# Attention and spatial gating that leave their results as features: exponentials scaled before they are turned, values standing and mixing weights streaming

## The chip, the cores and the metric

One core of one Trainium2 chip. The metric is the device time of one execution in microseconds (us); the time of a kernel is the median of its runs. TensorE multiplies (the profile calls it PE, its weight loads PEld), VectorE is DVE, ScalarE ACT, GpSimd POOL, SyncE SP.

## The reference, cut to what matters

A first block of four layers on 512 tokens of width 1024 (gated linear attention GLA, spatial gating SGU, forget-gate attention FOX, GLA again), and a second block of two layers with 256 further context tokens: an even mixer (a delta-rule network GDN beside latent attention MLA), an odd one (neighbourhood attention NA beside grouped attention GQA), each with a feed-forward layer.

```python
def sgu_mixer(h, w_in, ln_g, ln_b, w_s, b_s, w_out):
    u, v, z = jnp.split(h @ w_in, 3, axis=-1)
    u = jax.nn.gelu(u)
    v = layer_norm(jax.nn.gelu(v), ln_g, ln_b)
    ...
    mixed = jnp.einsum('gts,bnsgd->bntgd', w_causal, vc) + b_s.T[None, None, :, :, None]
    sg = u * mixed.reshape(B, S, SGU_WIDTH)
    return (sg * jax.nn.silu(z)) @ w_out

def fox_mixer(h, w_in, b_f, g_q, g_k, w_out):
    ...
        s = s + F[:, :, lo:hi, None] - F[:, :, None, :hi]
        p = jax.nn.softmax(jnp.where(causal, s, -jnp.inf), axis=-1).astype(v.dtype)
        outs.append(jnp.einsum('bhqk,bhkd->bhqd', p, v[:, :, :hi]))
    ...
    return (o * jax.nn.silu(z)) @ w_out
```

MLA, GQA and NA are attentions of the same form; each mixer's result goes through an output matrix, is normalized, multiplied by a gate computed from the condition, and added to the residual.

## The kernel before, in words

The kernel is five hand-written engine programs. Each engine's order is the order of its code; `wait_ge` on another engine's counter holds an engine, and everything behind it on that engine, until a named step is done (`B`, `A`, `V`, `G` are the counters of PE, ACT, DVE, POOL). fp32 products are made of three products of high and low parts (`pe_product`, lines 400 to 402); ACT writes the high part (L349 for weights) and DVE the low part (L356). Weights come through a ring of four slots.

**Attention** (`pe_attention`, `act_attention`, `dve_attention`) runs over units, one unit being one head and 128 queries: FOX 4 tiles of queries x 16 heads, with 128, 256, 384 and 512 keys; MLA in two groups of 4 heads, 4 latent tiles with 768 keys and 2 context tiles with 256; GQA 4 tiles x 8 heads with 768 keys; NA 4 tiles x 8 heads with 512. That is 176 units, 88 pairs. An iteration of the loop takes a pair and does on PE, in this order: turn the exponentials of unit n-2 (`turned`, L902, one 128x128 transposition for each 128 keys), the scores of n and n+1 (L893), turn those of n-1, transpose an older output (`output`, L924), multiply the turned tiles with the values of n-2 and n-1 (`values`, L917). ACT copies the turned tile of the odd unit (of both where the scores are masked) back to SBUF (`probs`, L955), computes the exponentials of n and n+1 with their sums (L969, and the reading of the accumulator), and copies the output out (`out_copy`, L978). DVE copies the turned tile of the even unit (L1002) and inverts the sums (L1006), adds masks (L1464 in FOX, L2937 in NA), takes the maxima (L1023), and multiplies the transposed output, 128 queries x 64 columns, by the inverse of the sum (`done`, L1031). The values standing, the product comes out as features x queries; `output` turns it to queries x features, where the sum belongs to a partition. In FOX 7 iterations also carry a piece of the next modulation (`pe_chunk`, L558); in group 0 of MLA DVE does the gating of GDN's output beside (L2754, L2757).

**End of a mixer.** `to_feat` turns the result once more, to features x tokens: PE transposes (L710, 32 of 128x128, 48 in the even mixer), ACT copies the high part (L729), DVE makes the low part (L739). `dve_gate` (L747), `pe_gate` (L756, 16 matmuls that spread the gate, 32 in the even mixer) and `act_gate` (L765) follow, and `pe_end` multiplies with the output matrix and waits for the whole of `feat` first.

**SGU** keeps u, v and z as tokens x features. The mix is 32 matmuls of 128x256 (L1376), the mixing weights standing and the values streaming. POOL multiplies u and z (L1354, 4 of 128x1024, once all of z is there); DVE adds the bias and multiplies (L1441, 16 of 128x256).

## Time and profile before

| | |
|---|---|
| runs | 3508.07, 3514.5, 3508.91 us; median 3508.91 |
| profiled execution | 3506.47 us, its span 3504.7 us |
| busy, share of the span | PE 3195.7 us (91%), DVE 1706.0 (49%), ACT 1220.5 (35%), POOL 284.6 (8%) |
| FOX attention, 723 to 865 us | PE busy 124.27 of 142.00, granted clock 0.92 |
| MLA group 0, 1891 to 1962, and 1, 1992 to 2061 | 58.20 of 71.00 and 57.00 of 69.00, clock 0.98 and 1.00 |
| GQA, 2878 to 2985 | 83.83 of 107.00, clock 0.93 |
| NA, 2985 to 3054 | 56.83 of 69.00, clock 0.94 |
| SGU, 477 to 495 | 7.55 of 18.00, clock 0.80; DVE 14.80 |

"Busy" is the time in which an engine ran instructions; the idle time before an instruction is shown in brackets behind it with the engine, the tile and the line whose end it waited for. The granted clock is TensorE's, as a share of full speed. An x24 behind a line means that so many instructions stand in it, and the time before it is that of all together.

### The profile page before, as it was taken

The page shows a single profiled execution, that of the slowest core. Times are in us where ns is not written, and L with a number is a line of the kernel's source. Part 1 is how long each engine was busy: PE and PEld are TensorE (multiplying, and loading weights), DVE is VectorE, ACT ScalarE, POOL GpSimd, SP SyncE. Part 2 cuts the span into 40 slices and gives each one's busy share as a digit, 9 for nine tenths or more (in the row PEclk, how much of TensorE's full clock was granted, in tenths as well). Part 3 has the DMA queues.
Part 4 walks back from the last instruction along what each step waited for, and adds up shares of the span by engine and source line. Part 5 has one row for each costly group of instructions (what it writes and reads, how often), then busy time and mean ns, then how long its engine had stood idle before and what let it go on. Part 6 is the DMA issues. An engine that isn't in the chain of part 4 may idle for free.

```text
span 3504.7 us, 55559 instructions
## 1 busy us (share of the span) xinstructions
PE 3195.7 (91%) x23754; PEld 2597.7 (74%) x23754; DVE 1706.0 (49%) x2816; ACT 1220.5 (35%) x2195; POOL 284.6 (8%) x284
## 2 busy tenths in 40 slices
PE   6988988998999799899998789999999888889998
PEld 4767767755777687788886568888887775578886
DVE  3255435445433556667765545333334346644344
ACT  3325324346341465322224444211112425642221
POOL 0020010000002000133330000000000101000000
PEclk9999999989999999899998999999999989999999
DMA  5282222272224122132121001212121313013221
GB/s 203 92 299 88 96 97 73 99 282 77 74 81 168 59 71 75 55 109 76 63 71 41 25 1 45 74 64 72 49 72 52 92 50 72 1 44 113 96 97 72
DMA packets 164064, 301.32 MB, mean 86 GB/s; under 512 B 9606, under 2 KB 30919, under 8 KB 163561
## 3 DMA queue, kind: packets, MB, share of 16 engines
q1 hardware_dynamic: 148064, 278.71, 23.3%
q10 hardware_dynamic: 13641, 11.55, 1.0%
q0 software_dynamic: 2112, 7.50, 0.8%
q8 instruction: 187, 3.06, 0.4%
q14 instruction: 60, 0.49, 0.0%
HBM read 289.62 MB, written 6.76 MB: 85 GB/s over the span
## 4 chain that ended last, share of the span: by engine, by line
PE 76%; DVE 15%; ACT 6%; issue 1%; DMA 1%; POOL 0%; ACTq 0%; DVEq 0%; SPq 0%; POOLq 0%
PE psum L400 17%; PE psum L401 17%; PE psum L402 17%; PE psum L2278 5%; PE psum L893 4%; PE psum L917 3%; PE psum L902 3%; PE psum L558 2%; DVE weights_r L356 2%; DVE arena L816 1%; DVE x_lat L819 1%; PE psum L2342 1%; PE psum L2350 1%; DVE feat_r L739 1%; PE psum L756 1%
## 5 line engine op out<-in xcount | busy, mean ns | idle before, releaser
L356 DVE TENSOR_TENSOR weights_r<-weights,weights_r 128x2048 fp32r<-128x2048 f32 (+2 forms) x170 | 368.3, 2188 | 551.9 <-ACT weights_r L349 551.7
L400 PE MATMUL psum<-feat_r,weights_r 128*128 128x512 f32 (+1 forms) x1552 | 544.6, 351 | 14.7 <-DVE feat_r L697 12.4
L400 PE MATMUL psum<-weights_r,feat_r 128*128 128x512 f32 (+2 forms) x1344 | 531.5, 395 | 23.7 <-DVE feat_r L697 14.9
L401 PE MATMUL psum<-feat_r,weights_r 128*128 128x512 f32 (+1 forms) x1552 | 542.8, 350 | 0.0
L402 PE MATMUL psum<-feat_r,weights_r 128*128 128x512 f32 (+1 forms) x1552 | 542.0, 349 | 0.0
L402 PE MATMUL psum<-weights_r,feat_r 128*128 128x512 f32 (+2 forms) x1344 | 524.3, 390 | 0.0
L401 PE MATMUL psum<-weights_r,feat_r 128*128 128x512 f32 (+2 forms) x1344 | 524.3, 390 | 0.0
L349 ACT ACTIVATE weights_r<-weights 128x2048 fp32r<-128x2048 f32 (+2 forms) x170 | 306.5, 1825 | 600.9 <-DMA weights<-in_w_ffn_gate 224.9
L400 PEld LDWEIGHTS psum<-feat_r,weights_r 128*128 128x128 f32 x1552 | 296.1, 191 | 58.4 <-DVE feat_r L697 12.8
L402 PEld LDWEIGHTS psum<-feat_r,weights_r 128*128 128x128 f32 x1552 | 296.0, 191 | 37.9
L401 PEld LDWEIGHTS psum<-feat_r,weights_r 128*128 128x128 f32 x1552 | 296.1, 191 | 37.4
L400 PEld LDWEIGHTS psum<-weights_r,feat_r 128*128 128x128 f32 x1344 | 258.7, 192 | 75.6 <-DVE feat_r L697 15.8
L402 PEld LDWEIGHTS psum<-weights_r,feat_r 128*128 128x128 f32 x1344 | 257.6, 192 | 51.5
L401 PEld LDWEIGHTS psum<-weights_r,feat_r 128*128 128x128 f32 x1344 | 258.6, 192 | 49.0
L400 PE MATMUL psum<-weights_r,arena_r 128*128 128x512 f32 x440 | 173.5, 394 | 10.0 <-DVE arena L1834 6.2
L401 PE MATMUL psum<-weights_r,arena_r 128*128 128x512 f32 x440 | 172.1, 391 | 0.0
L402 PE MATMUL psum<-weights_r,arena_r 128*128 128x512 f32 x440 | 172.0, 391 | 0.0
L675 POOL CAST feat_r<-feat 128x512 fp32r<-128x512 f32 x76 | 49.1, 646 | 1393.5 <-ACT feat L667 1393.5
L1023 DVE TENSOR_REDUCE small<-psum 128x1 f32<-128x768 f32 (+4 forms) x176 | 121.7, 691 | 32.1 <-PE psum L893 22.4
L667 ACT ACTIVATE feat<-psum,small 128x128 f32<-128x128 f32 x304 | 109.0, 480 | 27.3 <-PE psum L636 24.2
L558 PE MATMUL psum<-weights,cond 128*32 128x512 f32 x768 | 100.5, 669 | 13.7 <-DVE feat L2496 8.6
L400 PEld LDWEIGHTS psum<-weights_r,arena_r 128*128 128x128 f32 x440 | 83.1, 189 | 30.5 <-DVE arena L1834 6.4
(472 smaller groups left out, 4587.2 us busy)
## 6 DMA issues: line engine op xcount, KB each, us to landing
weights<-in_w_mod SPq DMA_DIRECT2D x48, 2048.0 KB, 12.6
weights<-in_gla_w_in SPq DMA_DIRECT2D x24, 1024.0 KB, 7.4
weights<-in_w_ffn_gate SPq DMA_DIRECT2D x20, 1024.0 KB, 6.3
weights<-in_w_ffn_up SPq DMA_DIRECT2D x20, 1024.0 KB, 5.1
weights<-in_w_ffn_down SPq DMA_DIRECT2D x20, 1024.0 KB, 6.2
weights<-in_fox_w_in SPq DMA_DIRECT2D x16, 1024.0 KB, 6.8
weights<-in_sgu_w_in SPq DMA_DIRECT2D x12, 1024.0 KB, 6.2
weights<-in_gla_w_out SPq DMA_DIRECT2D x8, 1024.0 KB, 6.6
```

Source lines behind the costliest of these rows:

```text
L349: act.e.activation(WEI_r[:, s * SLOT + HALF:s * SLOT + HALF + n], WEI_t[:, s * SLOT:s * SLOT + n], ACT.Copy).then_inc(*A.put(("weights", c ...
L356: dve.e.tensor_tensor(WEI_r[:, s * SLOT:s * SLOT + n], WEI_t[:, s * SLOT:s * SLOT + n], WEI_r[:, s * SLOT + HALF:s * SLOT + HALF + n].bitc ...
L400: pe.e.matmul(ps, lh, rh, start=first, stop=False)
L401: pe.e.matmul(ps, lh, rl, start=False, stop=False)
L402: done = pe.e.matmul(ps, ll, rh, start=False, stop=last)
L558: done = pe.e.matmul(ps[32 * j:32 * j + 32, :], cond_at(mod, k, b), where[k][0], start=b == 0 and k < 4, stop=b == 1 and k >= 4)
L667: act.e.activation(FL_plain[:, k, t * P:(t + 1) * P], K.at[at][:, m * P:(m + 1) * P], ACT.Identity, bias=PRE_B[:, c0 + k:c0 + k + 1], scal ...
L893: done = pe.e.matmul(ps[m][:, n0:n0 + w], lt, rh, start=first, stop=last)
L902: done = pe.e.transpose(ps[:, j * P:(j + 1) * P], PR[n % 3][:, j * P:(j + 1) * P], ident)
L917: done = pe.e.matmul(ps[half, 0:P], units[m]["values"][j], PTR[m % 2][:, j * P:(j + 1) * P], start=j == 0, stop=j == last)
L1023: dve.e.tensor_reduce(NEGM[:, i:i + 1], src, AX.X, ALU.max, negate=True).then_inc(*V.put((tag, "max", n)))
L2278: done = pe.e.matmul(out_[rows, (h - heads[0]) * 64:(h - heads[0] + 1) * 64], lhsT[rows, h, :], rhs[rows] if len(rhs.shape) == 2 else rhs[ ...
```

## The change

1. **Attention.** DVE inverts a sum and multiplies the unit's whole tile of exponentials by it, in place and in SBUF, before PE turns the tile (`scaled`). PE's `turned` waits for that and no longer for ACT's exponential. The output, features x queries, is then final: `out_copy` writes it where the next step reads it. The output transpositions (88) and the products on 128x64 (176) go, and the loop is one iteration shorter.
2. **SGU.** u and z are computed as features x tokens. For the mix the values stand and the mixing weights stream: for each of 8 feature tiles a matmul that brings the bias and four of 128x128. POOL multiplies u and z for each feature tile as it arrives; DVE multiplies with the mix, ACT and DVE split the result row by row (`act_row`, `dve_row`), and `pe_end` waits for each row by itself. No `to_feat`; the gate is made early.
3. **FOX output.** z is computed as features x tokens, and the multiplication, the splitting and the gate's matmuls go on during z. No `to_feat`.
4. **Even and odd mixer.** MLA's half, and in the odd mixer both halves, are split row by row, without turning. GDN's half still goes through `to_feat`.

```diff
         def turned(n):
             nk = units[n]["nk"]
             ps = K.open(pe, (tag, "turned", n), *((4 + n % 2, 1) if narrow else (4, 2)))
-            pe.wait_ge(*A.of((tag, "exp", n)))
+            pe.wait_ge(*V.of((tag, "scaled", n)))
...
-        def output(n):
-            pair = n // 2
-            pe.wait_ge(*A.of((tag, "out", pair)))
-            pe.e.transpose(K.at[(tag, "values", pair)][:, P:2 * P], out_t[pair % 2],
-                           ident).then_inc(*B.put((tag, "output", pair)))
...
-            act.e.activation(out_t[pair % 2], K.at[(tag, "values", pair)][:, 0:P],
-                             ACT.Copy).then_inc(*A.put((tag, "out", pair)))
+            act.e.activation(units[n]["to"], K.at[at][:, 0:P], ACT.Copy).then_inc(*A.put(K.frees(A, at), (tag, "out", n // 2)))
...
+        def scaled(n):
+
+            nk, total = units[n]["nk"], SUM[:, n % 6:n % 6 + 1]
+            dve.wait_ge(*A.of((tag, "exp", n)))
+            dve.chain()
+            dve.e.reciprocal(total, total).then_inc(*V.put())
+            dve.chain()
+            dve.e.tensor_scalar(PR[n % 3][:, 0:nk], PR[n % 3][:, 0:nk], total, None, ALU.mult).then_inc(
+                *V.put((tag, "scaled", n)))
...
-        for n in range(0, last + 4, 2):
-            if 2 <= n < last + 2:
+        for n in range(0, last + 2, 2):
+            if n >= 2:
+                scaled(n - 2)
+                scaled(n - 1)
                 probs(n - 2)
                 probs(n - 1)
...
+    def act_row(act, tag, k, high, y):
+
+        act.chain()
+        act.e.activation(high, y, ACT.Copy).then_inc(*A.put((tag, "high row", k)))
+
+    def dve_row(dve, tag, k, low, y, high):
+        dve.wait_ge(*A.of((tag, "high row", k)))
+        dve.e.tensor_tensor(low, y, high.bitcast(F32), ALU.subtract).then_inc(*V.put((tag, "row", k)))
...
-        for t in LAT:
-            for h in range(2):
-                ps = K.open(pe, (T, "mix", t, h))
-                pe.wait_ge(*V.of((T, "ln")))
-                for n in range(2):
-                    gr = 2 * h + n
-                    done = pe.e.matmul(ps[:, n * 256:(n + 1) * 256], s_wsT[:, gr, :], s_v[:, t, gr * 256:(gr + 1) * 256],
-                                       start=True, stop=True)
-                done.then_inc(*B.put((T, "mix", t, h)))
+        for m in range(KT):
+            ps, g = K.open(pe, (T, "mix", m)), m // 2
+            pe.e.matmul(grid(ps, NLAT), s_ONE.broadcast_to((64, P)), rows_over(s_BHL[:, g * P:(g + 1) * P], NLAT),
+                        start=True, stop=False)
+            for t in LAT:
+                done = pe.e.matmul(ps[:, t * P:(t + 1) * P], s_v[:, t, m * P:(m + 1) * P], s_wsT[:, g, :], start=False,
+                                   stop=t == LAT[-1])
+            done.then_inc(*B.put((T, "mix", m)))
...
-        pe_linear_tok(pe, (T, "z"), feat_tile, KT, "fox_w_in", 3072, 1024, LAT)
+        pe_linear_feat(pe, (T, "z"), "fox_w_in", 3072, 1024, [(0, 512)],
+                       after={((T, "z"), 4, 0): lambda: pe_gate(pe, ("end", 2), 0)})
...
+        if i == 0:
+            act_to_feat(act, T, tiles, halves=(0,), between=lambda t: row(4 + t) if t < 4 else None)
+        else:
+            act.wait_ge(*B.of((W_, "na")))
+            for k in second_rows[1]:
+                row(k)
```

How the rows of an engine's program move: DVE in GQA, before. One iteration and the next one's beginning; `feat` holds the exponentials and turned tiles, `small` the sums and maxima.

```order
L1002 COPY feat<-psum 128x768 [waits dve_out,pe_out]
L1006 RECIPROCAL small<-small 128x1 [waits dve_out,act_out] x2
L1023 TENSOR_REDUCE small<-psum 128x1 [waits dve_out,pe_out] x2
L1031 TENSOR_SCALAR arena<-psum,small 128x64 [waits dve_out,pe_out]
L1031 TENSOR_SCALAR arena<-psum,small 128x64 [waits dve_out]
```

And with the change:

```order
L997 RECIPROCAL small<-small 128x1 [waits dve_out,act_out]
L999 TENSOR_SCALAR feat<-feat,small 128x768 [waits dve_out]
L997 RECIPROCAL small<-small 128x1 [waits dve_out,act_out]
L999 TENSOR_SCALAR feat<-feat,small 128x768 [waits dve_out]
L1009 COPY feat<-psum 128x768 [waits dve_out,pe_out]
L1027 TENSOR_REDUCE small<-psum 128x1 [waits dve_out,pe_out] x2
```

The inversion has moved ahead of the copy of the turned tile, with a multiplication of 128x768 behind each; the two products of 128x64 at the iteration's end are gone.

PE in the same iteration, before (`const` is the identity, so L902 and L924 are transpositions; L893 scores, L917 values):

```order
L902 MATMUL psum<-const,feat 128x128 [waits act_out]
L902 MATMUL psum<-const,feat 128x128 x5
L893 MATMUL psum<-arena 128x512 [waits act_out]
L893 MATMUL psum<-arena 128x512
L893 MATMUL psum<-arena 128x256 x2
L902 MATMUL psum<-const,feat 128x128 [waits dve_out]
L902 MATMUL psum<-const,feat 128x128 x5
L924 MATMUL psum<-const,feat 128x128 [waits act_out]
L917 MATMUL psum<-feat,arena 64x128 [waits act_out]
L917 MATMUL psum<-feat,arena 64x128 x11
```

And with the change (now L909 turns, L900 scores, L924 values):

```order
L909 MATMUL psum<-const,feat 128x128 [waits dve_out]
L909 MATMUL psum<-const,feat 128x128 x5
L900 MATMUL psum<-arena 128x512 [waits act_out]
L900 MATMUL psum<-arena 128x512
L900 MATMUL psum<-arena 128x256 x2
L909 MATMUL psum<-const,feat 128x128 [waits dve_out]
L909 MATMUL psum<-const,feat 128x128 x5
L924 MATMUL psum<-feat,arena 64x128 [waits act_out]
L924 MATMUL psum<-feat,arena 64x128 x11
```

The first turn waits for DVE where it waited for ACT, and the output's transposition is gone.

DVE at the end of SGU, before, from the last of 16 L1441 on (L739 the low parts, L747 the gate):

```order
L1441 SCALAR_TENSOR_TENSOR arena<-psum,param_cols,arena 128x256 [waits dve_out,pe_out]
L1441 SCALAR_TENSOR_TENSOR arena<-psum,param_cols,arena 128x256 [waits dve_out]
L739 TENSOR_TENSOR feat_r<-psum,feat_r 128x4x128 [waits act_out] x8
L747 TENSOR_TENSOR small<-mod_cols,param_cols 128x8 [waits dve_out,pe_out]
L681 SCALAR_TENSOR_TENSOR small<-mod_cols,param_cols 128x8 [waits dve_out]
L683 COPY small<-mod_cols 128x8
```

And with the change, from the weights' splitting on:

```order
L356 TENSOR_TENSOR weights_r<-weights,weights_r 128x2048 [waits act_out] x8
L587 TENSOR_TENSOR mod_cols<-psum,param_cols 128x4 [waits pe_out]
L587 TENSOR_TENSOR mod_cols<-psum,param_cols 128x4
L749 TENSOR_TENSOR small<-mod_cols,param_cols 128x8 [waits dve_out]
L1453 TENSOR_TENSOR arena<-psum,arena 128x512 [waits pool_out,pe_out] x2
L743 TENSOR_TENSOR feat_r<-arena,feat_r 128x512 [waits act_out]
L1453 TENSOR_TENSOR arena<-psum,arena 128x512 [waits pool_out,pe_out]
```

The gate (L749) stands ahead of the products now, and a product with the mix (L1453) and the low part of the row before it (L743) alternate eight times.

## Rows read from the trace of the kernel before

**Rows 1.** The chain of waits that ended last, share of the span by engine.

```profile
PE 76%; DVE 15%; ACT 6%; issue 1%; DMA 1%; POOL 0%; ACTq 0%; DVEq 0%; SPq 0%; POOLq 0%
```

**Rows 2.** Windows: length, then busy time of PE, PEld, DVE, ACT, POOL, clock, DMA.

```profile
750.00:755.00 5.00, 5.00 (x32) 1.11 (x24) 0.16 (x1) 0.00 (x0) 0.00 (x0) 0.61 0.89 297
830.00:835.00 5.00, 3.78 (x33) 2.48 (x35) 3.40 (x11) 3.60 (x9) 0.00 (x0) 1.00 0.01 3
509.50:514.50 5.00, 5.00 (x24) 4.13 (x23) 4.80 (x3) 1.65 (x2) 0.00 (x0) 1.00 0.00 0
```

**Rows 3.** Time line of an MLA pair, group 0: start, duration, engine, line, [idle before].

```profile
1930.28 0.32 PE L917 MATMUL psum<-feat,arena 128*64 128x128 f32 x1 [0.79 <-ACT arena L955]
...
1931.10 0.69 DVE L2754 TENSOR_TENSOR feat<-feat,arena 128x512 f32<-128x512 f32 x1
...
1931.12 0.19 ACT L969 ACTIVATION_READ_ACCUMULATOR feat<-psum,small 128x1 f32 x1
...
1931.75 0.88 PE L902 MATMUL psum<-const,feat 128*128 128x128 f32 x6
```

**Rows 4.** Groups by line and shape on DVE: busy us, mean ns of one.

```profile
L1006 DVE RECIPROCAL small<-small 128x1 f32<-128x1 f32 x176 | 28.9, 164 | 20.7 <-ACT feat L969 1.6 <-ACT x_ctx L969 1.3 <-DVE small L1006 0.5
L691 DVE TENSOR_SCALAR arena<-x_lat,small 128x1024 f32<-128x1024 f32 x32 | 24.1, 754 | 1.1
...
L2128 DVE TENSOR_SCALAR arena<-arena 128x256 f32<-128x256 f32 x6 | 2.1, 355 | 0.2
```

**Rows 5.** Time line of a GQA pair.

```profile
2923.77 0.19 ACT L969 ACTIVATION_READ_ACCUMULATOR feat<-psum,small 128x1 f32 x1
...
2924.39 0.88 PE L902 MATMUL psum<-const,feat 128*128 128x128 f32 x6
```

**Rows 6.** Time line of an NA pair.

```profile
3006.99 0.66 PE L917 MATMUL psum<-feat 128*64 128x128 f32 x8 [0.67 <-ACT feat L955]
3007.19 0.69 DVE L1023 TENSOR_REDUCE small<-psum 128x1 f32<-128x512 f32 x1
...
3008.02 0.66 PE L902 MATMUL psum<-const,feat 128*128 128x128 f32 x4
```

**Rows 7.** Time line of a FOX pair with 256 keys.

```profile
762.79 0.19 ACT L969 ACTIVATION_READ_ACCUMULATOR x_ctx<-psum,small 128x1 f32 x1
...
763.06 0.44 PE L902 MATMUL psum<-const,x_ctx 128*128 128x128 f32 x2
```

**Rows 8.** Time line of a FOX pair with 512 keys.

```profile
831.08 0.19 ACT L969 ACTIVATION_READ_ACCUMULATOR x_ctx<-psum,small 128x1 f32 x1
...
831.57 0.66 PE L902 MATMUL psum<-const,x_ctx 128*128 128x128 f32 x4
```

**Rows 9.** Time line of an MLA pair of context queries, 256 keys.

```profile
2054.44 0.44 PE L902 MATMUL psum<-const,feat 128*128 128x128 f32 x2
...
2055.10 0.70 PE L893 MATMUL psum<-feat 96*128 96x256 f32 x2 [0.22 <-ACT feat L969]
```

**Rows 10.** Time line of SGU's end.

```profile
478.96 7.13 DVE L356 TENSOR_TENSOR weights_r<-weights,weights_r 128x2048 fp32r<-128x2048 f32 x2 [38.55 <-ACT weights_r L349]
...
486.36 8.85 DVE L1441 SCALAR_TENSOR_TENSOR arena<-psum,param_cols,arena 128x256 f32<-128x256 f32 x16
...
506.39 0.77 PE L400 MATMUL psum<-weights_r,feat_r 128*128 128x512 f32 x1
```

**Rows 11.** Time line from z of FOX to the output product.

```profile
905.41 0.60 ACT L1582 ACTIVATE x_ctx<-psum 128x512 f32<-128x512 f32 x1 [4.84 <-PE psum L402]
...
908.23 4.88 DVE L739 TENSOR_TENSOR feat_r<-psum,feat_r 128x512 fp32r<-128x512 f32 x8 [1.50 <-ACT feat_r L729]
...
916.11 0.77 PE L400 MATMUL psum<-weights_r,feat_r 128*128 128x512 f32 x1
```

**Rows 12.** Time line of the even mixer's end.

```profile
2062.73 0.60 ACT L729 ACTIVATE feat_r<-psum 128x512 fp32r<-128x512 f32 x1 [2.30 <-PE psum L710]
...
2071.43 5.45 PE L756 MATMUL psum<-const,small 128*128 128x128 f32 x32 [2.98 <-DVE small L747]
```

More of the change, by code:

```diff
@@ L766, in act_gate, with pe_end @@
         A.mark((tag, "gates", v))
-    def pe_end(pe, tag, name, tiles, pre):
+    def pe_end(pe, tag, name, tiles, pre, src=feat_tile, ks=range(KT), by_k=()):
         beside = turned_beside(pre, tiles)
@@ L777, in pe_end, with ready @@
                 ends = [("weights", c)] if t == tiles[-1] else []
-                pe_product(pe, c, ps, [(feat_tile(k, t), where[k]) for k in range(KT)], [(tag, n0, t)] + ends)
+                def ready(k, t=t):
+                    pe.wait_ge(*V.of((tag, "row", k) if k in by_k else (tag, "feat", t, k // 4)))
+                pe_product(pe, c, ps, [(src(k, t), where[k]) for k in ks], [(tag, n0, t)] + ends, ready, ks)
                 if n0 and beside[j] is not None:
@@ L1397, in act_sgu @@
             act_side(act)
+        for m in range(KT):
+            act.wait_ge(*V.of((T, "y", m)))
+            act_row(act, ("end", 1), m, FH[:, m, 0:512], s_z[:, m, :])
     def dve_sgu(dve):
@@ L3158, in act_second_end, with row @@
         T = ("end", 4 + i)
-        y, name, tiles = second_y(i)
-        act_to_feat(act, T, tiles, by_columns=i == 1)
+        name, tiles = second_out[i]
+        def row(k):
+            y, high, low = second_row(i, k)
+            act_row(act, T, k, high, y)
+        if i == 0:
+            act_to_feat(act, T, tiles, halves=(0,), between=lambda t: row(4 + t) if t < 4 else None)
[3 more added lines that the diff above has]
+                row(k)
         for v in range(2 - i):
@@ L3167, in dve_second_end @@
         T = ("end", 4 + i)
-        y, name, tiles = second_y(i)
-        dve_to_feat(dve, T, tiles, by_columns=i == 1)
+        name, tiles = second_out[i]
+        if i == 0:
+            dve_to_feat(dve, T, tiles, halves=(0,))
+            dve.wait_ge(*B.of((T, "turned")))
+        for k in second_rows[i]:
+            y, high, low = second_row(i, k)
+            dve_row(dve, T, k, low, y, high)
         for v in range(2 - i):
```

251 lines of the change are left out of this document (129 added, 122 removed).

## The prediction

> **What bounds the kernel now.** I read the chain of waits first. TensorE holds 76% of it, VectorE 15%, ScalarE 6% [rows 1]: the time is TensorE's work plus the places where TensorE waits for the other two. So every part of the change is priced by one question: does TensorE start its next step earlier or later? Then I read the time line at the places that the change touches, and for each looked for what TensorE's next instruction waits on.
>
> In the attention loops TensorE is not busy throughout. In 5 us of FOX with 512 keys it works 3.78 us, at the full clock [rows 2]. In an MLA pair it idles .79 us ahead of `values`, for ScalarE's copy of the second turned tile [rows 3]; in a neighbourhood (NA) pair .67 us [rows 6]. Ahead of the first turn of a pair it is otherwise: in FOX with 256 keys the exponential's accumulator is read until 762.98 (762.79 + .19) and the turn starts at 763.06 [rows 7], .08 us behind. With 512 keys the exponential ends at 831.27 and the turn starts at 831.57, since TensorE has only then issued `values` [rows 8]; in MLA 1931.31 against 1931.75 [rows 3], in GQA 2923.96 against 2924.39 [rows 5]. I call this distance the slack: .08, .30, .44, .43 us. It decides what a longer step between exponential and turn costs.
>
> **Attention: the scaling ahead of the turn.** Removed per pair: one 128 × 128 transposition of the output, and two products of 128 × 64 on VectorE. Both lie beside the path: the transposition stands in the idle time ahead of `values`, and the products end while TensorE multiplies. I cost their going at nothing; the idle time ahead of `values` only gets longer. Added per pair: one reciprocal more on the path (164 ns [rows 4]) and a multiplication of the whole 128 × nk tile of exponentials in SBUF, twice. Only the first of the two delays anything, because the second turn of a pair comes after the scores. No row shows 128 × 768 or 512; two sizes do, 355 ns for 256 and 754 ns for 1024 columns [rows 4], a line of .52 ns per column. By it 128, 256, 384, 512, 768 columns take .29, .36, .42, .49, .62 us. Three hand-overs (ScalarE to VectorE, VectorE to itself, VectorE to TensorE) come on top; the one in rows 7 took .08 us, so I take .20 for the three, less than three times .08 because the old hand-over goes, with ends of .10 and .35.
>
> The delay of a pair is .16 + tile + .20 − slack:
> - FOX: 32 pairs, of which 6 have the modulation's weights' matmuls (`pe_chunk`) in front of the turn, which hide it. 128 keys .55 × 6 (slack .10), 256 keys .64 × 6, 384 keys .59 × 6 (slack .19), 512 keys .55 × 8: **+15.0**. The slacks of 128 and 384 keys are estimates between those of rows 7 and 8.
> - MLA, latent queries, 16 pairs: .16 + .62 + .20 − .44 = .55, +8.8. In six pairs of group 0 VectorE also has two gating products of .69 us (one at 1931.10 [rows 3]), now in front of the scaling; without the two old products they begin .6 us earlier and end near 1931.87, .56 behind the exponential: +3.4. Eight context pairs of 256 keys: the turn, at 2054.44, would be .64 late, but the scores behind it wait until 2055.10 for the second exponential anyway [rows 9]; .25 comes through: +2.0. Together **+14.2**.
> - GQA, 16 pairs of 768 keys: .16 + .62 + .20 − .43 = .55–.56: **+9.0**.
> - NA, 16 pairs of 512 keys: here VectorE is still in the second maximum until 3007.88 (3007.19 + .69) and the turn starts at 3008.02 [rows 6], so slack is only .14: .16 + .49 + .20 − .14 = .71: **+11.4**.
>
> Sum +49.6 over 88 pairs, .56 each. The .79 or .67 of idle time ahead of `values` does not pay for it: that wait is for a copy of a turned tile, and the tile comes later by the same amount. With the hand-overs at .10 the sum is 41, at .35 it is 63. The loops also end an iteration sooner (no output transposition and product at the end): estimates of FOX .5, MLA .8 for both groups, the step from GQA to NA .6: **−2.0**; the ends are 0 and −3.
>
> At this place a rule and the rows can be weighed. The estimated .62 us for 768 columns rests on a line through two rows. The Trainium skill ("VectorE: DVE Perf Modes", "The perf-mode tier table") says that such an operation on fp32 in SBUF runs at twice the base rate and one with two tensors at the base rate. The measured 754 ns for 1024 columns agrees with the doubled rate; at the base rate, by 2293 ns for 2048, 768 columns would cost about .3 us more per pair, some +20 in all, and the page gives no reason for that here.
>
> **SGU.** Before: TensorE's mix waits for VectorE, whose weight splitting (two of 7.13 us together) runs until 486.09 while GpSimd's multiplication of u and z runs beside it; then 16 products, until 495.21 (8.85 us), then TensorE's turning, then copy and difference, gate, and the first output product starts at 506.39 [rows 10]. After: the values stand and the mixing weights stream, and the result is in feature layout. VectorE does 8 products and 8 differences of 128 × 512, .61 us each (8 in 4.88 [rows 11]): 9.8 us. GpSimd's part comes before, inside z, so I let the splitting end at 484.0 and the gate at 484.6; the bound is 486.1, where it ends now. Rows land until 494.8. TensorE takes each row as it lands, so the first product, which now starts at 506.39 and needs 24 matmuls, 5 us at the full clock [rows 2] and some .8 more for the slow first ones (.77 us for the first, as at 916.11 [rows 11]), to 512.3, is over at about 495.9: −16.4. I take **−15.5** for a clock that is still low; ends −12 and −17. The ten or so small operations for the bias lie in VectorE's idle time ahead of SGU's v and cost nothing; if they came late they would cost their 2.5 us.
>
> **FOX output.** Before, z ends at 905.4 (ScalarE takes it at 905.41) and the first output product starts at 916.11 [rows 11]. After, z comes in feature layout, each of its 8 parts is multiplied and split while the next is computed, and the gate's 16 matmuls stand inside z (+2.0, an estimate below the 2.7 us that half of 32 took where the clock was rising, at 2071.43 [rows 12]). The product starts at about 907.4 and only its last three matmuls wait, which the 21 ahead of them cover (4.6 us). That is 8.7, and 1.0 for matmuls that begin at the full clock (.77 us for the first at 916.11): **−9.7**.
>
> **Ends of the even and the odd mixer.** Even: the MLA half needs no turning, but ScalarE copies six tiles and four rows of 768 in turn. The first tile is there near 2061.8, about .9 earlier than 2062.73 [rows 12], since the last output's transposition and products no longer stand in front; 6 × .60 + 4 × .90 (one and a half times a tile) and gaps end near 2069.4, one tile difference (.61) and four rows (4 × .92) near 2073.7, the gate's matmuls start at 2074.0 instead of 2071.43 [rows 12]: **+2.6**. Odd: the rows end about 1.5 us sooner, and a TensorE that stood idle meanwhile does the gate at half clock, about 1 us slower: **0**, ends −2 and +2.
>
> **Sum.** +49.6 − 2.0 − 15.5 − 9.7 + 2.6 = +25.0. The profiled execution took 3506.47 us (span 3504.7), so 3531.5; the median of the runs shown, 3508.91, lies 2.4 higher, so **3534 us**, .7% slower. A measurement of this kernel can tell about .2% (7 us) from no change.
>
> **Rivals.**
> - **A: the clock falls in the attention loops.** TensorE would idle in about a third of a pair if the sum above holds. For: in one stretch of the same loop the granted clock is .61 [rows 2], near the lower of its two levels, 1.2 GHz, and every matmul there lasts twice as long. Against: with a quarter idle it was granted 1.00 [rows 2]. If a quarter of the pairs (22) run at the lower level, with about 1 us of doubled matmuls on each one's path: +22, 3556 us. The Trainium skill ("TensorE: Matmul & The Clock Gate", "A second HAM failure mode: psum-queue depth-cycling") describes this: short idle stretches between groups of matmuls make the clock swing, and speed is lost between bursts; by that rule the change is worse than my sum, while the row at 830 us does not show it yet. Chance .20.
> - **B: faster.** The delay of the turn is swallowed by the idle time ahead of `values` (.79 and .67 us [rows 3, 6]). It needs ScalarE's copy of the second turned tile to be timed by ScalarE's own queue or by VectorE's maxima and not by TensorE. Then attention adds nothing and −2.0 − 15.5 − 9.7 + 2.6 = −24.6 is left: 3484 us. It decides where less than .28 us of .56 comes through (24.6 / 88). Against it: the rows name ScalarE's copy as what TensorE waits for [rows 3, 6], and that copy is made right behind the turn. Chance .11.
> - **C: both cancel.** About half comes through: 3502 to 3516. Chance .07.
> - My forecast, 3516 to 3546: .62.
>
> The range leaves out the far half of A and most of B: 3511 to 3558. Slower .82, same .07, faster .11.
>
> **What would show it.** Right: in the profile after, the first turn of each pair has idle time ahead of it, ended by VectorE's multiplication, of .5 to .7 us; an MLA pair takes about half a us more from one `values` to the next; the mixes' stretch in SGU is 15 us shorter. Step by step wrong: a multiplication of 768 columns far from .62 us; FOX's clock near .6 in its 256 and 512 keys (A); pairs as long as before (B). The prediction is wrong if the attention stages together gain less than 30 us or more than 70.

## The result, and the profile after

The changed kernel took 3550.12 us in the median of four runs (3545.56 to 3551.88), the kernel before 3508.49: 1.0117 times as long, 95% interval 1.0102 to 1.0132. It is slower, as forecast, and inside the range, but by 41.6 us and not by 25. Its profiled execution has a span of 3548.4 us, 43.7 more than before.

The chain of waits of the changed kernel, by engine, answers to [rows 1]:

```profile
PE 73%; DVE 17%; ACT 7%; issue 1%; DMA 1%; POOL 0%; ACTq 0%; DVEq 0%; SPq 0%; POOLq 0%
```

VectorE's share has grown by two hundredths, TensorE's has fallen by three. Where it grew, the costliest groups tell: the turn (L909 now) has idle time ahead of it that VectorE ends. The idle time stands behind the second bar, with what ended it.

```profile
L909 PE MATMUL psum<-const,feat 128*128 128x128 f32 x544 | 88.0, 294 | 49.8 <-DVE feat L999 44.6
```

In the kernel before the same group had 13.0 us of idle time, of which 10.8 ended with the exponential:

```profile
L902 PE MATMUL psum<-const,feat 128*128 128x128 f32 x544 | 86.1, 290 | 13.0 <-ACT feat L969 10.8 <-DVE feat L1002 2.1
```

And the groups of the scaling itself, by shape (busy us, mean ns of one):

```profile
L999 DVE TENSOR_SCALAR feat<-feat,small 128x768 f32<-128x768 f32 x64 | 46.8, 732 | 2.2
...
L999 DVE TENSOR_SCALAR feat<-feat,small 128x512 f32<-128x512 f32 x32 | 15.6, 486 | 1.1
...
L999 DVE TENSOR_SCALAR x_ctx<-x_ctx,small 128x384 f32<-128x384 f32 x16 | 6.7, 421 | 0.7 <-DVE small L997 0.2
```

486 ns and 421 ns are the .49 and .42 us of the line through [rows 4]. 732 ns for 768 columns is not its .62, and a mean can hide two kinds: the time line shows 622 ns nearly everywhere, and two that took some 4 us. More on those below.

A pair of GQA in the time line after, against [rows 5]:

```profile
2954.04 0.19 ACT L968 ACTIVATION_READ_ACCUMULATOR feat<-psum,small 128x1 f32 x1
2954.27 0.16 DVE L997 RECIPROCAL small<-small 128x1 f32<-128x1 f32 x1 [0.72 <-ACT feat L968]
...
2954.46 0.62 DVE L999 TENSOR_SCALAR feat<-feat,small 128x768 f32<-128x768 f32 x1
...
2955.14 0.88 PE L909 MATMUL psum<-const,feat 128*128 128x128 f32 x6 [0.41 <-DVE feat L999]
```

The exponential ends at 2954.23, the reciprocal starts .04 later, the multiplication .03 behind it, the turn .06 behind that: three hand-overs of .13 us together. Before, the turn stood .43 behind the exponential's end; now it stands .91 behind it, .48 later, and pairs that were 5.53 us apart are 6.01 apart.

From the two time lines I took where each stage begins and ends, and how far after lags behind before at that point:

| stretch | lag at its end | gained (−) or lost (+) | forecast |
|---|---|---|---|
| start to SGU's input (the gate at 280.42 before, 282.57 after; not touched by the change) | +2.2 | +2.2 | 0 |
| SGU, to FOX's first scores (723.62, 708.98) | −14.6 | −16.8 | −15.5 |
| FOX attention, to its last values (861.14, 869.48) | +8.3 | +23.0 | +14.5 |
| FOX output, to the next layer's gate (1195.76, 1194.77) | −1.0 | −9.3 | −9.7 |
| next layer, to MLA's first scores (1891.46, 1892.30) | +0.8 | +1.8 | 0 |
| MLA, to its last values (2060.11, 2077.50) | +17.4 | +16.6 | +13.4 |
| end of the even mixer, to GQA's first scores (2882.31, 2900.01) | +17.7 | +0.3 | +2.6 |
| GQA and NA, to NA's last values (3052.96, 3095.95) | +43.0 | +25.3 | +19.8 |
| end of the odd mixer and the rest | +43.7 | +0.7 | 0 |

The places that were to gain did: 26.1 us against 25.2. All that is missing lies in the attention loops: 64.9 us against 47.7.

The ordinary pairs are not late by more than forecast. Read from the starts of `values` in both time lines, an ordinary pair is late by .64 us in FOX with 256 keys (forecast .64), .54 with 384 (.59), .47 with 512 (.55), .38 in MLA (.55), .94 where gating stands in front (1.11), .20 in MLA's context pairs (.25), .48 in GQA (.55) and .71 in NA (.71). With the numbers of pairs of the forecast, and .35 for 128 keys, these make about 43 us, six below the 49.6 of the sum. So some 20 us come from a few pairs that are longer by far. Three places hold most of them.

**GQA, where GpSimd works.** Two pairs took 13.49 and 7.67 us. VectorE's time line there:

```profile
2927.30 3.89 DVE L999 TENSOR_SCALAR feat<-feat,small 128x768 f32<-128x768 f32 x1
2931.30 0.16 DVE L997 RECIPROCAL small<-small 128x1 f32<-128x1 f32 x1
2931.49 4.48 DVE L999 TENSOR_SCALAR feat<-feat,small 128x768 f32<-128x768 f32 x1
2936.08 0.96 DVE L1009 COPY feat<-psum 128x768 f32<-128x768 f32 x1
2937.14 2.02 DVE L1027 TENSOR_REDUCE small<-psum 128x1 f32<-128x768 f32 x2
```

And GpSimd's at the same time: three additions of NA's window mask, of 4.50, 4.82 and 4.82 us, end to end from 2926.27 to 2940.34.

```profile
2926.27 14.07 POOL L3021 TENSOR_TENSOR feat<-feat,arena 128x2048 f32<-128x2048 f32 x3 [132.01 <-DMA feat<-rpb_spans]
```

In the kernel before they ran beside the same loop, and its pairs there took 5.53 us like all others:

```profile
2907.85 13.49 POOL L2997 TENSOR_TENSOR feat<-feat,arena 128x2048 f32<-128x2048 f32 x3 [133.71 <-DMA feat<-rpb_spans]
```

In the changed kernel a multiplication that starts within one of the additions ends .42 us after that addition has ended (at 2931.19 and 2935.97, the additions at 2930.77 and 2935.55). The copy and the maxima, which read PSUM, take what they always take, and so does the reciprocal of one column. Windows of 5 us (length, busy time of PE, PEld, DVE, ACT, POOL, then the granted clock) show what follows:

```profile
2925.00:2930.00 5.00, 1.68 (x26) 1.29 (x24) 4.14 (x4) 3.07 (x6) 3.73 (x1) 1.00 1.06 223
2930.00:2935.00 5.00, 3.75 (x12) 2.33 (x14) 4.86 (x3) 0.00 (x0) 5.00 (x2) 0.55 1.07 241
2935.00:2940.00 5.00, 2.67 (x14) 1.61 (x12) 3.85 (x4) 1.24 (x2) 5.00 (x2) 0.50 0.98 357
2940.00:2945.00 5.00, 5.00 (x36) 3.86 (x34) 2.52 (x5) 1.83 (x5) 0.34 (x1) 0.59 0.01 5
```

TensorE idles 3.67 us in one piece, and then its clock falls to the lower of its two levels for 10 us. The two pairs cost 9.1 us more than two ordinary ones.

**FOX, behind the splitting of side weights.** The first pair that both turns and scores 512 keys took 8.96 us, and 5.70 before. VectorE after, at that place:

```profile
823.72 4.48 DVE L356 TENSOR_TENSOR weights_r<-weights,weights_r 128x2048 fp32r<-128x2048 f32 x2
828.12 0.23 DVE L587 TENSOR_TENSOR mod_cols<-psum,param_cols 128x8 f32<-128x8 f32 x2
828.46 0.16 DVE L997 RECIPROCAL small<-small 128x1 f32<-128x1 f32 x1
828.66 0.49 DVE L999 TENSOR_SCALAR x_ctx<-x_ctx,small 128x512 f32<-128x512 f32 x1
```

The exponential had ended at 826.34, the reciprocal starts at 828.46: it stands in VectorE's queue behind two weight splits and the folding. TensorE's turn, at 829.20, has 2.04 us of idle time ahead of it. In the kernel before VectorE was just as busy there, but no turn waited for it: the exponential ended at 825.57, and the turn followed without idle time:

```profile
825.69 1.11 PE L902 MATMUL psum<-const,x_ctx 128*128 128x128 f32 x4
```

In the changed kernel the clock is at its lower level in this stretch:

```profile
825.00:830.00 5.00, 2.35 (x16) 1.89 (x16) 4.66 (x8) 2.31 (x6) 0.00 (x0) 0.50 0.14 54
830.00:840.00 10.00, 8.97 (x42) 5.00 (x40) 3.96 (x10) 3.84 (x9) 0.00 (x0) 0.59 0.01 2
```

**The clock alone.** In FOX with 256 keys three pairs in a row took 4.47, 4.39 and 8.69 us, where 2.71, 2.70 and 6.55 stood and 3.35 is ordinary now. The stretch from 755 to 760 us was granted .50; in the kernel before the stretch from 755 to 765 had 1.00 (two rows of after, then one of before).

```profile
755.00:760.00 5.00, 4.40 (x23) 2.37 (x26) 2.86 (x11) 2.53 (x9) 0.00 (x0) 0.50 0.02 7
760.00:765.00 5.00, 5.00 (x34) 1.23 (x26) 0.05 (x1) 0.14 (x1) 0.00 (x0) 0.70 0.18 22
...
755.00:765.00 10.00, 8.82 (x74) 5.88 (x70) 7.49 (x29) 7.63 (x24) 0.00 (x0) 1.00 1.05 391
```

The same three pairs ran at the lower level in every profile of a kernel that scales the whole tile ahead of the turn (also e1 and e5 to e8 below), and in none of the others (the kernel before, e2 to e4, e9, e10).

MLA's first pair is 3.8 us longer than before (16.36 us from first scores to first values, 12.54 before), but 1.7 us of that lie in its first scores, which stand ahead of the loop's first multiplication (before, then after):

```profile
1891.46 2.82 PE L893 MATMUL psum<-feat 96*128 96x512 f32 x8 [1.33 <-DVE arena L2890]
...
1892.30 4.51 PE L900 MATMUL psum<-feat 96*128 96x512 f32 x8 [1.33 <-DVE arena L2915]
```

These 1.7 us are not the change's: the second profile of the changed kernel (e5 below) has 2.82 us there, and 14.88 from scores to values, while e3, whose pairs are as long as those of the kernel before, has 4.50. What is left beyond the .94 of a pair with gating is 1.2 us here and 1.4 in e5, with .50 from 1901 to 1906.

### The profile page after: what moved, and what is told of

The parts are those of the page before. It is cut to its first block, busy times and chain, and to the rows that moved or that the text cites. A ratio compares the mean times of both kernels' runs of the same rounds, so it can differ in the third digit from the quotient of the medians.

```text
span 3548.4 us, 55168 instructions
## 1 busy us (share of the span) xinstructions
PE 3192.6 (90%) x23586; PEld 2584.5 (73%) x23586; DVE 1746.0 (49%) x2814; ACT 1223.0 (34%) x2193; POOL 284.6 (8%) x289
## 4 chain that ended last, share of the span: by engine, by line
PE 73%; DVE 17%; ACT 7%; issue 1%; DMA 1%; POOL 0%; ACTq 0%; DVEq 0%; SPq 0%; POOLq 0%
PE psum L401 17%; PE psum L402 17%; PE psum L403 17%; PE psum L2304 5%; PE psum L900 4%; PE psum L909 3%; PE psum L559 2%; DVE weights_r L356 2%; DVE small L1027 1%; DVE arena L823 1%; DVE feat L999 1%; DVE x_lat L826 1%; ACT feat L968 1%; PE psum L2368 1%; PE psum L2376 1%
## 5 line engine op out<-in xcount | busy, mean ns | idle before, releaser
L401 PE MATMUL psum<-feat_r,weights_r 128*128 128x512 f32 (+1 forms) x1744 | 620.7, 356 | 19.6 <-DVE feat_r L698 12.4
L402 PE MATMUL psum<-feat_r,weights_r 128*128 128x512 f32 (+1 forms) x1744 | 617.7, 354 | 0.0
L403 PE MATMUL psum<-feat_r,weights_r 128*128 128x512 f32 (+1 forms) x1744 | 617.0, 354 | 0.0
L401 PE MATMUL psum<-weights_r,feat_r 128*128 128x512 f32 (+2 forms) x1088 | 430.0, 395 | 20.2 <-DVE feat_r L698 14.9
L402 PE MATMUL psum<-weights_r,feat_r 128*128 128x512 f32 (+2 forms) x1088 | 423.7, 389 | 0.0
L403 PE MATMUL psum<-weights_r,feat_r 128*128 128x512 f32 (+2 forms) x1088 | 423.4, 389 | 0.0
L401 PEld LDWEIGHTS psum<-feat_r,weights_r 128*128 128x128 f32 x1744 | 332.4, 191 | 72.2 <-DVE feat_r L698 12.8
L402 PEld LDWEIGHTS psum<-feat_r,weights_r 128*128 128x128 f32 x1744 | 332.5, 191 | 44.9
L403 PEld LDWEIGHTS psum<-feat_r,weights_r 128*128 128x128 f32 x1744 | 331.9, 190 | 45.4
L401 PEld LDWEIGHTS psum<-weights_r,feat_r 128*128 128x128 f32 x1088 | 209.7, 193 | 61.5 <-DVE feat_r L698 15.9
L403 PEld LDWEIGHTS psum<-weights_r,feat_r 128*128 128x128 f32 x1088 | 209.2, 192 | 41.0
L402 PEld LDWEIGHTS psum<-weights_r,feat_r 128*128 128x128 f32 x1088 | 209.8, 193 | 38.7
L401 PE MATMUL psum<-weights_r,arena_r 128*128 128x512 f32 x504 | 198.5, 394 | 10.0 <-DVE arena L1860 6.2
L402 PE MATMUL psum<-weights_r,arena_r 128*128 128x512 f32 x504 | 197.2, 391 | 0.0
L403 PE MATMUL psum<-weights_r,arena_r 128*128 128x512 f32 x504 | 196.9, 391 | 0.0
L909 PE MATMUL psum<-const,feat 128*128 128x128 f32 x544 | 88.0, 294 | 49.8 <-DVE feat L999 44.6
L909 PEld LDWEIGHTS psum<-const,feat 128*128 128x128 f32 x544 | 62.3, 147 | 79.7 <-DVE feat L999 58.7
L401 PEld LDWEIGHTS psum<-weights_r,arena_r 128*128 128x128 f32 x504 | 95.3, 189 | 33.1 <-DVE arena L1860 6.4
```

Of the source, the lines that this page charges most:

```text
L401: pe.e.matmul(ps, lh, rh, start=first, stop=False)
L402: pe.e.matmul(ps, lh, rl, start=False, stop=False)
L403: done = pe.e.matmul(ps, ll, rh, start=False, stop=last)
L909: done = pe.e.transpose(ps[:, j * P:(j + 1) * P], PR[n % 3][:, j * P:(j + 1) * P], ident)
```

## Experiments

**e1, e6: GpSimd's additions in pieces.**

```diff
-            pool.e.tensor_tensor(tv, tv, rows_over(w_nam[:, kind, :], 64), ALU.add).then_inc(*G.put((W_, "bias", kind)))
+            for part in range(8):
+                piece = tv[:, part * 8:part * 8 + 8, :]
+                pool.e.tensor_tensor(piece, piece, rows_over(w_nam[:, kind, :], 8), ALU.add)...
```

> The changed kernel, with GpSimd's three additions of NA's window mask (128 x 2048, about 4.5 us each) cut into eight pieces each. Nothing else moves. Theory 1 (GpSimd at work holds up VectorE's multiplication of the exponentials in SBUF: two of them took 3.89 and 4.48 us in GQA instead of .62): a piece holds it up for .6 us at most, so the two shrink to 1.3 us or less, TensorE does not idle 3.7 us there, the clock does not fall there, and GQA is 7 to 10 us shorter: 3540 to 3543 us. Theory 2 (the two long ones are of another cause, or VectorE waits until GpSimd has nothing left): no change, 3550 us.

Measured: the profiled run took 3541.27 us, but the three timed ones 3549.26 to 3550.11, so the median is 3549.59 (1.0113 times before, 1.0096 to 1.013). In the profile the two multiplications have shrunk to .80 and .71 us beside pieces of .72:

```profile
2929.39 6.16 POOL L3023 TENSOR_TENSOR feat<-feat,arena 128x256 f32<-128x256 f32 x8
...
2931.10 0.80 DVE L999 TENSOR_SCALAR feat<-feat,small 128x768 f32<-128x768 f32 x1
2931.96 0.88 PE L909 MATMUL psum<-const,feat 128*128 128x128 f32 x6 [0.59 <-DVE feat L999]
2932.20 0.71 DVE L999 TENSOR_SCALAR feat<-feat,small 128x768 f32<-128x768 f32 x1
```

The two pairs take 6.19 and 6.11 us, and the clock stays at 1.00 there:

```profile
2930.00:2935.00 5.00, 4.41 (x44) 3.09 (x42) 3.62 (x7) 2.14 (x5) 5.00 (x8) 1.00 1.06 287
```

So the profile shows theory 1's mechanism. The timed runs do not show its gain, and so the kernel ran once more, beside the changed kernel on the same chip.

> GpSimd's additions in eight pieces, again. In the first look its profiled run was 3541 us and 10 us shorter in GQA, its timed runs were 3549 to 3550. Theory 1 (GpSimd's long instructions cost about 9 us in every run, and the first timed runs lost it elsewhere by the clock): against the changed kernel beside it 6 to 10 us less in the profiled run and in the timed ones. Theory 2 (the timed runs of the changed kernel don't have the two long multiplications, or not always, since the additions fall at another point of a pair): no difference in the timed runs.

> The changed kernel once more, as the measure on this chip for the three beside it. As before: 1.0117 times the kernel before, GQA with two multiplications of about 4 us, the pairs as long as in the first profile. If the time or the clock of single runs strays by more than 5 us, that much of any difference beside it says nothing.

Measured: the changed kernel 3547.85 us (3545.65 to 3549.62; 1.0102, 1.008 to 1.0123), the pieces 3542.18 (3535.97 to 3546.31; 1.0084, 1.0056 to 1.0112). The changed kernel had two multiplications of 4.67 and 4.34 us again and GQA and NA took 183.3 us from first to last values, and 175.0 with the pieces; in the first profiles it was 181.9 and 174.9. That is 7 to 8 us in both pairs of profiles, and 6 in these medians, whose intervals overlap: it is the profiles that show the gain. That the first timed runs show nothing (1.0113, against 1.0117 and 1.0102 of the changed kernel) stays open: they have no trace, only a mean clock of .949 against .954 in the profiled run; they may have lost it elsewhere, which was not seen.

**e2: one column instead of the tile.** The rest of the tile is left undivided.

```diff
-            dve.e.tensor_scalar(PR[n % 3][:, 0:nk], PR[n % 3][:, 0:nk], total, None, ALU.mult)...
+            dve.e.tensor_scalar(PR[n % 3][:, 0:1], PR[n % 3][:, 0:1], total, None, ALU.mult)...
```

> The changed kernel, where the multiplication ahead of the turn takes one column of the tile instead of all; the rest of the exponentials is left without its division. The wait, the reciprocal and the hand-overs stay. Theory 1 (a pair is late by reciprocal, tile and hand-overs): the tile's .29 to .62 us fall to about .17, so the pairs become shorter by about .1 (128 keys), .2 (256), .3 (512 keys, FOX and NA) and .4 us (768 keys), 20 to 25 us over 88 pairs, and .1 to .3 us a pair stay on top of the kernel before; with GQA's two long multiplications gone or not, 3516 to 3530 us. Theory 2 (the size of the tile is hidden, the wait and the lower clock are what costs): less than 10 us, over 3540 us.

Measured: 3507.81 us, .9994 times before (.9984 to 1.0003). More than either theory gave: 42 us less than the changed kernel. The multiplication takes

```profile
L999 DVE TENSOR_SCALAR feat<-feat,small 128x1 f32<-128x1 f32 x112 | 24.0, 214 | 3.9
```

.21 us, .41 less than with 768 columns, and GQA's pairs are 5.60 us apart, .41 less than 6.01. NA's and FOX's with 512 keys lose .27 (4.55 and 4.54), MLA's .31, FOX's with 256 keys .14. So the tile's size goes into a pair one to one, but for MLA (.31 of .41): about 20 us over all pairs. Some 13 more are long pairs: GQA has none (all at 5.60, though GpSimd works there as before), and FOX's three at the lower clock are gone (3.21 and 3.22), with the clock at full:

```profile
750.00:755.00 5.00, 3.44 (x32) 1.94 (x34) 3.69 (x14) 3.52 (x12) 0.00 (x0) 1.00 0.50 181
755.00:760.00 5.00, 5.00 (x47) 2.21 (x40) 1.00 (x5) 1.68 (x6) 0.00 (x0) 1.00 0.46 138
```

With .14 us less idle time in each, these pairs ran at the upper level. The pair behind the side weights stays long, at 8.69. What is left of the 42 us was not placed.

**e7: the folding later.**

```diff
                 scaled(n - 2)
                 scaled(n - 1)
+                if att_side(n - 2, sides):
+                    dve_fold(dve)
...
                 dve_chunk(dve)
-                dve_fold(dve)
```

> The changed kernel, where VectorE's folding of the modulation in FOX (two small additions that wait for TensorE's matmuls of the side work) comes one iteration later, behind the two multiplications of the exponentials and no longer in front. Theory 1 (the multiplication stands in VectorE's queue behind the folding: in the pair after the last side work it began 2.0 us after the exponential): the seven pairs after side work become shorter by .3 to .5 us, the one at 825 us by about 2 us and what the clock gave on top (up to 2.5): 4 to 7 us less than the changed kernel. Theory 2 (the lower clock alone makes these pairs long): less than 2 us.

Measured: 3548.07 us (3546.25 to 3553.4; 1.0105, 1.0083 to 1.0127): no gain. The pairs behind side work lost .13 to .15 us (2.52 to 2.39, 3.44 to 3.31), the long one went from 8.95 to 8.80, and the pair behind it, at the lower clock, from 5.94 to 6.29. The expectation had the right queue and the wrong instruction:

```profile
823.47 4.49 DVE L356 TENSOR_TENSOR weights_r<-weights,weights_r 128x2048 fp32r<-128x2048 f32 x2
828.06 0.16 DVE L997 RECIPROCAL small<-small 128x1 f32<-128x1 f32 x1
```

With the folding gone the reciprocal starts right behind the splits, at 828.06: the two weight splits, 4.49 us, are what it stands behind. That they be moved was not tried.

**e8: the product at the base rate.**

```diff
-            dve.e.tensor_scalar(PR[n % 3][:, 0:nk], PR[n % 3][:, 0:nk], total, None, ALU.mult)...
+            dve.e.tensor_tensor(PR[n % 3][:, 0:nk], PR[n % 3][:, 0:nk], total.broadcast_to((P, nk)), ALU.mult)...
```

> The changed kernel, where the multiplication ahead of the turn reads two tensors (the tile, and the inverse spread along the row) and so runs at VectorE's base rate, .96 us for 768 columns instead of .62 by the rows of such products. Same wait, same place. Theory 1 (GpSimd holds up only a multiplication at the doubled rate): no multiplication in GQA beyond 1.3 us; the pairs grow by .14 (256), .2 (512) and .34 us (768 keys), some 20 us, less 9 us in GQA: about 3560 us. Theory 2 (GpSimd holds up any product of VectorE in SBUF): the two long ones stay near 4 us, 3570 us.

Measured: 3574.22 us (3569.23 to 3585.33; 1.0181, 1.0154 to 1.0209). The pairs grew as expected (GQA 6.01 to 6.37, MLA 6.95 to 7.29, NA 4.82 to 5.02), but FOX's with 256 keys by half of it (3.35 to 3.42). But theory 1 of the hold-up falls:

```profile
2949.03 4.88 DVE L999 TENSOR_TENSOR feat<-feat,small 128x768 f32<-128x768 f32 x1
...
2958.44 5.12 DVE L999 TENSOR_TENSOR feat<-feat,small 128x768 f32<-128x768 f32 x1
```

A product of two operands in SBUF is held up as well; the doubled rate is not the condition.

**e4: SGU alone, in the kernel before.** The diff is the SGU part of the change as shown ahead of the prediction, with `act_row`, `dve_row` and `pe_end` by rows.

> The kernel before with the SGU part of the change alone (u and z as features, mix with the values standing, rows split one by one, no turning). Theory 1: SGU's end is 15.5 us shorter as forecast, 3493 us, between 3491 and 3497. Theory 2 (part of the gain seen in the changed kernel comes from a shifted clock or from GpSimd's work elsewhere): 3498 us or more.

Measured: 3494.55 us, .9953 times before (.9937 to .9969): 16.5 us less by the ratio and 17.1 by the medians. The gain belongs to SGU and does not hang on anything else in the change.

**e3, e9: the division at the output, in feature layout.**

```diff
-            pe.wait_ge(*V.of((tag, "scaled", n)))
+            pe.wait_ge(*A.of((tag, "exp", n)))
...
+        def inverse(n):
+            ps = K.open(pe, (tag, "values", n // 2), 6 + n // 2 % 2)
+            for m in (n, n + 1):
+                pe.wait_ge(*V.of((tag, "inverse", m)))
+                half = slice(64 * (m % 2), 64 * (m % 2) + 64)
+                pe.e.matmul(ps[half, P:2 * P], SUM[:, m % 6:m % 6 + 1].broadcast_to((P, 64)), ident, start=True, stop=True)
...
+        def done(n):
+            at = (tag, "values", n // 2)
+            dve.wait_ge(*A.of((tag, "out", n // 2)))
+            dve.chain()
+            dve.e.tensor_tensor(units[n]["to"], units[n]["to"], K.at[at][:, P:2 * P], ALU.mult)...
```

`inverse` stands ahead of `values`, where TensorE idled before; DVE's reciprocals stand behind the copies again, where they stood in the kernel before.

> The changed kernel, with the division moved from the exponentials to the output in feature layout: TensorE again turns right behind the exponential; beside the values it spreads the two inverse sums over 64 rows each (two small matmuls into the same bank), ScalarE copies the output to its place and VectorE multiplies it there by the spread inverses, one product of 128 x 128 per pair. Theory 1 (all of the loss is the longer step between exponential and turn, and what it brings with it, clock and GpSimd): the attention loops are as long as in the kernel before and the savings at SGU and FOX's output stay, 3508.5 - 24.6 = 3484 us, 3478 to 3492. Theory 2 (the feature layout of the output itself costs, by ScalarE's or VectorE's place at the end of a pair): 3500 us or more.

Measured: 3486.30 us (3481.89 to 3489.22), .9931 times before (.9916 to .9946). The profile of a GQA pair:

```profile
2937.34 0.43 DVE L1011 RECIPROCAL small<-small 128x1 f32<-128x1 f32 x2
...
2938.47 0.44 PE L917 MATMUL psum<-const,small 128*64 128x128 f32 x4
...
2939.44 1.53 PE L931 MATMUL psum<-feat,arena 128*64 128x128 f32 x24 [0.53 <-ACT feat L962]
...
2939.99 0.29 DVE L1034 TENSOR_TENSOR arena<-arena,psum 128x128 f32<-128x128 f32 x1
2940.27 0.19 ACT L976 ACTIVATION_READ_ACCUMULATOR feat<-psum,small 128x1 f32 x1
...
2940.90 0.88 PE L909 MATMUL psum<-const,feat 128*128 128x128 f32 x6
```

The spreading of the inverse sums takes .44 us out of the idle time ahead of `values` (.53 left of .79 and more); the turn at 2940.90 follows the exponential's end, 2940.46, by .44 again. Pairs are 5.53, 6.57 and 4.11 us apart, as in the kernel before. The output's feature layout costs nothing by itself; theory 2 falls.

> The division at the output again, with more rounds: .993 times the kernel before (24 us less), between .991 and .995, the pairs of MLA, GQA and NA at 6.57, 5.53 and 4.11 us as in the kernel before.

Measured: 3485.36 us (3475.35 to 3489.11), .9932 (.9918 to .9946).

**e10: and the second turned tile copied in halves.**

```diff
+                    act.e.activation(PTR[n % 2][:, 0:cut], K.at[at][:, 0:cut], ACT.Copy)...
+                    act.e.activation(PTR[n % 2][:, cut:nk], K.at[at][:, cut:nk], ACT.Copy)...
```

> The division at the output, and ScalarE's copy of the second turned tile of each pair in two halves, so that the values' matmuls begin after the first half. Theory 1 (a pair's path runs over this copy, as the idle time ahead of the values says, .79 us in MLA and GQA and .67 in NA): pairs of 768 keys become .3 to .4 us shorter, of 512 keys .25, of 256 keys .1 or nothing: about 32 x .35 + 24 x .25, so 15 us less than the division at the output alone, some 3470 us. Theory 2 (the path runs over the exponential and the maxima, and the second half's copy holds up the next exponential on ScalarE): no gain, or a loss of .2 us a pair for the second instruction's fixed part.

Measured: 3481.33 us (3475.84 to 3488.35), .9928 (.9913 to .9942): not to be told from e9, where theory 1 asked for 15 us. NA's pairs went from 4.11 to 3.93 and FOX's with 512 keys from 4.34 to 4.15, GQA's from 5.53 only to 5.50, and MLA's became longer, 6.57 to 6.64. The idle time ahead of `values` did shrink to .21 us:

```profile
2940.37 1.53 PE L930 MATMUL psum<-feat,arena 128*64 128x128 f32 x24 [0.21 <-ACT feat L963]
```

That did little in pairs of 768 keys: in e10's own chain of waits a GQA pair consists of the two half copies (.49 and .39 us), both exponentials (1.00 each), the scores (1.56) and the second turn (.82), and the values are not in it. In the changed kernel they were not in it either (its chain, one GQA pair, start, length, what):

```profile
2946.33 0.82 ACT feat L954
...
2947.23 1.00 ACT feat L968 x2
...
2948.26 0.17 DVE small L997
...
2948.45 0.63 DVE feat L999
...
2949.13 0.87 PE psum L909 x6
2950.01 1.49 PE psum L900 x8
2951.50 0.82 PE psum L909 x6
```

Copy, exponential, reciprocal, multiplication, turn, scores, second turn, copy again: 6.0 us, and `values` is not in it.

## Why the prediction was right, and what it left out

- **Direction and range: right.** 3550 us lies between 3511 and 3558, and slower had .82. That the range holds it is in part luck: it lies above the forecast's own band, 3516 to 3546, in the part that was added for rival A, and GpSimd and VectorE's queue, which the prediction had not priced, put 13 us of it there.
- **The delay of a pair: right, somewhat large.** .56 us on average in the sum, about .49 measured (43 us over 88 pairs). The tiles took what the line through [rows 4] gave (.62, .49, .42); the three hand-overs took .13 us in GQA instead of .20, and the idle time ahead of its first turn is .41 us, a little below the .5 to .7 that was named as a sign. MLA's delay is still .1 below what this leaves: the eight matmuls of the scores took 2.75 us in an ordinary pair after and 2.84 before, and the rows don't say why. Experiments e2 and e8 show that what is added between exponential and turn goes into the pair one to one, both ways, with MLA's exception in e2.
- **The idle time ahead of `values` does not pay for it (rival B): right.** No ordinary pair is late by less than .20 us.
- **SGU −15.5, FOX output −9.7: right**, −16.8 and −9.3; SGU's was shown alone in e4. Its −15.5 allowed for a clock that is still low; it was 1.00 from 480 to 500 us, where .88 and .50 stood before. The even mixer's end was put at +2.6 and its gate came 1.4 us later by the lag (18.7 against 17.4 at the last values), of which little was left afterwards.
- **Rival A, the clock: it came in part, beside the forecast and not instead of it.** The step that failed is the choice of one of the two. FOX's three pairs (3.7 us beyond ordinary ones) fell to the lower level with nothing else late there, MLA's first pair cost some 1.2 us more by it, and in e2, with a little less idle time, FOX's ran at the full clock. The price was right, about 1 us a pair, but it fell on four pairs and not on 22; and matmuls at the lower level took 1.6 to 1.9 times as long (a FOX turn .69 us for .44, GQA's values 2.83 for 1.53), not twice. The row at 830 us, a quarter idle at 1.00, was read as evidence against; it spoke for its own stretch, since FOX's ordinary pairs with 512 keys stayed at 1.00 after the change, and not for the shorter pairs with 256. The Trainium skill ("TensorE: Matmul & The Clock Gate", "A second HAM failure mode: psum-queue depth-cycling") had said that short idle stretches between groups of matmuls make the clock swing. In FOX's 256 keys the trace agrees; in the ordinary pairs of 512 and 768 keys, at 1.00 throughout, it does not.
- **Who stands in front of the new wait on its engine: asked for MLA's gating, not for FOX's side work.** The sum took the six pairs in which TensorE's side matmuls hide the multiplication as free, which they are, and left out that VectorE's part of the side work comes afterwards, in front of the next multiplication: 3.9 us in the two pairs at 825 us, with the clock that fell there.
- **GpSimd was not looked at in the attention loops.** The term "multiplication of 768 columns, .62 us" holds for 62 of 64. The additions of NA's mask stood in the time line of the kernel before, beside the same loop, and cost it nothing there, since no instruction of VectorE in that loop, but for reciprocals of one column, had both its operand and its result in SBUF. The change puts 32 such into GQA: 9 us, shown by e1 and e6 in the profiles. The price stood in the prediction's own rows: the two weight splits of [rows 10] took 7.13 us (2.77 and 4.40) beside GpSimd's multiplication of u and z, where the other 150 of that size in the kernel before took 2.28 to 2.29 us each. The prediction used this in SGU, where it let the splits end 2.1 us sooner once GpSimd is done, and did not ask the same of GQA.

The sum, mended: 43 for ordinary pairs, 9 for GpSimd, 4 behind the side weights, 5 for the clock make 61 of the 65 measured in the attention loops, and MLA's first scores, which the change did not touch, are 1.7 more; the loops' shorter ends, put at −2.0, do not show. That so little is left is helped by terms that cancel: NA's first pair took 6.24 us at a clock of .63 before and 4.58 at full clock after, 2.4 less than its share of the 43, while e5, the same kernel, has 6.16 there. At this place and in MLA's first scores the clock gave or took some 1.6 us from one execution of the same kernel to the next.

The lesson of e3 is in the same numbers. The change took two things together: the output as features, which saves the turning, and the division ahead of the turn, which was to make that possible. Only the second costs. With the division at the output, where a small matmul spreads the inverse sums, the kernel takes .9932 of the kernel before where the changed one takes 1.0117, some 65 us less, and beats both.

## What to carry to other kernels

An operation that is put between two steps of the chain that bounds a loop costs its whole length in every turn of the loop, and the idle time that follows later in the same turn does not pay for it; look for the place in the loop where the engine idles anyway, and put the work there. Before a wait is moved to another engine, list everything that stands in that engine's queue ahead of it in every kind of iteration, the rare ones too, and what the other engines do to its operands' memory meanwhile: a row that takes longer than all its like, as the splits of [rows 10] did, is a price to be explained before it is needed. A longer idle time in each turn has a second price, the clock, which comes in a few stretches and not everywhere: price it as an addition to the forecast, not as its alternative.

## What the runs showed of the hardware

An instruction of VectorE that reads and writes SBUF waited for a running instruction of GpSimd: multiplications of .62 us took 3.89 to 4.67 us beside additions of 128 x 2048 that take 4.50 us undisturbed and 4.82 behind such a multiplication, .71 and .80 beside pieces of .72, and a product with two operands in SBUF 4.88 and 5.12 instead of .96. In the kernel before, a weight split, two operands in SBUF, took 4.40 us instead of 2.29 beside a multiplication of 128 x 1024. A reciprocal or product of one column did not wait (.16 and .21 us), nor did copies and maxima of 768 columns that read PSUM (.96 us each). The Trainium skill ("SBUF — State Buffer", "SBUF: two separate sides") says that VectorE, in a mode that uses two ports or with two SBUF inputs, and GpSimd share a pair of ports, and that whoever starts first holds it for the whole instruction; the rows agree with both cases, and e8 with the second. Read ahead of the prediction, it would have given the GpSimd term.

The clock answered to small differences: three pairs of FOX with 256 keys ran at 1.00 in e2, and with .14 us more idle time each, or more, they fell to .50 in all six profiles that scale the whole tile. After 3.67 us without work TensorE's six transpositions took 1.54 us instead of .88.
